# End of the bidirectional scan: take-up of y per PSUM bank, norm weights applied ahead, single-tile start of the output projection

### Which function is being tuned?

```python
y_x, _, _ = ssd_bidir(xs_x, B_x, C_x, dt_x, ...)          # forward and backward scan, 12 heads of 64
# mixer_output:
y = y + xs.reshape(b, L, SSD_HEADS, SSD_HEAD_DIM) * d_skip[:, None]
y = y.reshape(b, L, SSD_WIDTH).astype(xs.dtype)           # 768 channels
y = rms_norm_2(y * jax.nn.silu(z), g_ssd)                 # mean of squares over the 768 channels
return jnp.concatenate([fourier_mix(u_f), y], axis=-1) @ w_out    # 256 + 768 channels -> 1024
```

### What does the change do?

Three parts. (1) The last scan step signals after each PSUM bank, and VectorE takes up y bank by bank; the low part of the two Fourier tiles is made before step e = 3 instead of after it. (2) ScalarE multiplies the gated tiles by the norm's weights into a new tile `zg`, right behind the squares, so that normalising is a plain multiply by `r2`. (3) The normalised tiles go in groups of 1, 1, 2, 2 instead of 2, 2, 2, and the projection takes tiles 2 and 3 of slabs 0 and 1 first, then tiles 4 to 7 of slab 0 and slab 1, then slabs 2 and 3.

```diff
@@ -58,6 +58,8 @@
 BLOCK2_0 = DEPTH * LAYER_SLABS
 NF3 = 3 * DEPTH
 OUT_PIECES = ((0, slice(0, D)), (1, slice(0, D // 2)), (1, slice(D // 2, D)))
+NORMED = ((0, 1), (1, 1), (2, 2), (4, 2))
+YCAT_LO = {0: 1, 2: 2, 3: 3, 4: 4, 6: 5}
 SUMS2 = (1, 2, 3, 5, 6)
 SUM_AT = {0: (0, D, S), 1: (3, 768, S), 2: (3, D, S), 4: (1, D, ST)}
 N_ADA = 24
@@ -309,6 +311,7 @@
     pre = at("pre", [P, 3, S], F32, a0 + 4096)
     cex = at("cex", [P, 3, S], F32, a0 + 7168)
     zex = at("zex", [P, 2, S], F32, a0 + 10240)
+    zg = at("zg", [P, XC, S], F32, a0 + 4096)
     cb_t = at("cb_t", [P, NG, S], F32, a0 + 12288)
     b_t = at("b_t", [P, NG, S], F32, a0 + 12288)
     hstate = at("hstate", [P, 2, 2, 768], F32, c0)
@@ -1072,10 +1075,12 @@
         for j in range(XC // 2):
             act.wait_ge(y_gated, j + 1)
             act.activation(sq[:, 2 * j:2 * j + 2, :], z_t[:, 2 * j:2 * j + 2, :], ACT.Square).then_inc(sq2_ready, 1)
+            for m in (2 * j, 2 * j + 1):
+                act.activation(zg[:, m, :], z_t[:, m, :], ACT.Identity, scale=vec2("g_ssd")[:, m:m + 1])
         rsqrt2(1)
-        for j in range(1, 4):
-            act.wait_ge(y_normed, j)
-            act.activation(hhi[:, 2 * j:2 * j + 2, :], z_t[:, 2 * j - 2:2 * j, :], ACT.Copy).then_inc(ycat_hi_ready, 1)
+        for j, (m, n) in enumerate(NORMED):
+            act.wait_ge(y_normed, j + 1)
+            act.activation(hhi[:, 2 + m:2 + m + n, :], zg[:, m:m + n, :], ACT.Copy).then_inc(ycat_hi_ready, 1)
         cut_hi(b2 + FFN30)
 
         def out_gate(k, src):
@@ -1724,7 +1729,8 @@
                 out = ps[64 * (h % 2):64 * (h % 2) + 64, h // 4, (h // 2 % 2) * S + tt * P:(h // 2 % 2) * S + (tt + 1) * P]
                 ins = pe.matmul(out, xdt[:, tt, d, 64 * h:64 * h + 64], seg[e][:, h, :], start=False, stop=(d == 1),
                                 skip_group_check=True)
-            return ins
+                if e == 3 and h % 4 == 3:
+                    ins.then_inc(y_done, 1)
 
         carried(0)
         pe.wait_ge(uz_evac, 8)
@@ -1739,15 +1745,15 @@
         carried(3)
         within(2)
         turned(3)
-        within(3).then_inc(y_done, 1)
+        within(3)
 
         def wout(q, first, last):
 
             slot = weights(b2 + WOUT20 + q) if first == 0 else PLACE[b2 + WOUT20 + q] % NS
             for c in range(2):
                 for k in range(first, last):
-                    if q == 0 and c == 0 and k % 2 == 0:
-                        pe.wait_ge(ycat_lo_ready, k // 2 + 1)
+                    if q == 0 and c == 0 and k in YCAT_LO:
+                        pe.wait_ge(ycat_lo_ready, YCAT_LO[k])
                     ins = block3(out_tile(2 * q + c), slot, c * KT + k, hhi[:, k, :], hlo[:, k, :],
                                  start=(k == 0 and (c == 0 or q == 3)), stop=(k == KT - 1), skip=True)
                 if q == 3 and c == 0 and last == KT:
@@ -1760,9 +1766,12 @@
         sums2(1, XC, 3, sq[:, :, :], [5, 6, 7])
         wout(2, 0, 2)
         wout(3, 0, 2)
-        for q in range(4):
-            wout(q, 2, KT)
-
+        wout(0, 2, 4)
+        wout(1, 2, 4)
+        wout(0, 4, KT)
+        wout(1, 4, KT)
+        wout(2, 2, KT)
+        wout(3, 2, KT)
 
         three = ((3, sq), (1, mix_gsq), (2, mix_xg))
 
@@ -2483,7 +2492,14 @@
                 tail_x[:, 48 + 12 * e:60 + 12 * e].rearrange("p (b h) -> p b h", b=2).unsqueeze(3).to_broadcast([P, 2, 6, 64]),
                 ALU.mult).then_inc(yoff_ready, 1)
 
+        def ycat_low(j, first, src):
+            dve.wait_ge(ycat_hi_ready, j + 1)
+            k = slice(first, first + src.shape[1])
+            tt_(hlo[:, k, :], src, hhi[:, k, :].bitcast(F32), ALU.subtract).then_inc(ycat_lo_ready, 1)
+
         for e in range(4):
+            if e == 3:
+                ycat_low(0, 0, u_t[:, :, :])
             carried_scale(e)
             within_weights(e)
             if e == 0:
@@ -2492,13 +2508,8 @@
             if e == 1:
                 z_clamp(2)
 
-        def ycat_low(j, src):
-            dve.wait_ge(ycat_hi_ready, j + 1)
-            tt_(hlo[:, 2 * j:2 * j + 2, :], src, hhi[:, 2 * j:2 * j + 2, :].bitcast(F32), ALU.subtract).then_inc(ycat_lo_ready, 1)
-
-        ycat_low(0, u_t[:, :, :])
-        dve.wait_ge(y_done, 1)
         for j in range(XC // 2):
+            dve.wait_ge(y_done, j + 1)
             for m in (2 * j, 2 * j + 1):
                 ins = dve.scalar_tensor_tensor(xs_t[:, m, :], xs_t[:, m, :], vec2("d_skip")[:, m:m + 1],
                                                ps_flat[:, m * S:(m + 1) * S], ALU.mult, ALU.add)
@@ -2508,14 +2519,26 @@
             tt_(y2, y2, xs_t[:, 2 * j:2 * j + 2, :], ALU.mult).then_inc(y_gated, 1)
         dve.wait_ge(y_gated, XC // 2)
         norm2(1, 3, 768)
-        for j in range(XC // 2):
-            for m in (2 * j, 2 * j + 1):
-                ins = dve.scalar_tensor_tensor(z_t[:, m, :], z_t[:, m, :], vec2("g_ssd")[:, m:m + 1],
-                                               r2[:, :], ALU.mult, ALU.mult)
-            ins.then_inc(y_normed, 1)
-            if j >= 1:
-                ycat_low(j, z_t[:, 2 * j - 2:2 * j, :])
-        ycat_low(XC // 2, z_t[:, XC - 2:XC, :])
+
+        def y_norm(j):
+
+            m, n = NORMED[j]
+            y = zg[:, m:m + n, :]
+            tt_(y, y, r2[:, :].unsqueeze(1).to_broadcast([P, n, S]), ALU.mult).then_inc(y_normed, 1)
+
+        def y_low(j):
+
+            m, n = NORMED[j]
+            ycat_low(j + 1, 2 + m, zg[:, m:m + n, :])
+
+        y_norm(0)
+        y_norm(1)
+        y_low(0)
+        y_low(1)
+        y_norm(2)
+        y_norm(3)
+        y_low(2)
+        y_low(3)
 
         pair = "p a b -> p (a b)"
```

### What did one profiled run look like?

How to read it: one execution, slowest core, us unless ns; L and a number is a source line. 1 busy time by engine, 2 the same in 40 slices (tenths; PEclk the granted TensorE clock), 3 DMA queues, 4 the chain that set the end, 5 groups by cost and what they waited for, 6 DMA issues and landing times.

```text
span 1638.3 us, 29853 instructions
## 1 busy us (share of the span) xinstructions
PE 1619.6 (99%) x13128; PEld 1555.0 (95%) x13128; DVE 1296.0 (79%) x1459; ACT 921.0 (56%) x1087; POOL 205.4 (13%) x122
## 2 busy tenths in 40 slices
PE   9999999999999999999999999999999999999998
PEld 8999978999999999999987899999999988899998
DVE  7888878678789887997878678885898598796655
ACT  6554655675464455545556685464565557454544
POOL 1000100000140001200100000032323358400000
PEclk9999999999999999999999999999999999999999
DMA  7667654434556665767754434555554434145551
GB/s 289 224 261 280 243 186 173 146 138 176 210 211 245 251 248 197 268 254 260 272 183 178 146 138 159 193 214 185 200 189 175 153 107 150 58 146 185 205 182 76
DMA packets 47520, 317.56 MB, mean 194 GB/s; under 512 B 5280, under 2 KB 8096, under 8 KB 9888
## 3 DMA queue, kind: packets, MB, share of 16 engines
q1 hardware_dynamic: 47248, 315.64, 53.0%
q10 hardware_dynamic: 144, 0.02, 0.0%
HBM read 314.60 MB, written 1.05 MB: 193 GB/s over the span
## 4 chain that ended last, share of the span: by engine, by line
PE 90%; DVE 7%; ACT 2%; issue 1%; DMA 1%; SPq 0%; DVEq 0%; ACTq 0%
PE ps L1160 25%; PE ps L1161 25%; PE ps L1162 25%; PE ps L1353 3%; PE ps L1355 3%; PE ps L1354 3%; DVE wlo L1818 2%; PE ps L1367 1%; DVE pre L2417 1%; PE ps L1378 1%; DVE dA_rows L1818 1%; DVE tmp L1818 1%; DMA raw<-in_w_dram 1%; DVE qkA L1818 1%; PE ps L1574 0%
## 5 line engine op out<-in xcount | busy, mean ns | idle before, releaser
L1818 DVE TENSOR_TENSOR wlo<-raw,whi 128x2048 fp32r<-128x2048 f32 (+1 forms) x256 | 584.3, 2291 | 100.0 <-ACT whi L646 96.2
L646 ACT ACTIVATE whi<-raw 128x2048 fp32r<-128x2048 f32 (+1 forms) x264 | 500.2, 1906 | 220.3 <-DMA raw<-in_w_dram 219.5
L1160 PE MATMUL ps<-h1hi,whi 128*128 128x256 f32 x1792 | 501.9, 280 | 2.1 <-DVE wlo L1818 2.1
L1162 PE MATMUL ps<-h1lo,whi 128*128 128x256 f32 x1792 | 498.4, 278 | 0.0
L1161 PE MATMUL ps<-h1hi,wlo 128*128 128x256 f32 x1792 | 498.4, 278 | 0.0
L1160 PEld LDWEIGHTS ps<-h1hi,whi 128*128 128x128 f32 x1792 | 337.9, 189 | 5.5 <-issue 2.2
L1162 PEld LDWEIGHTS ps<-h1lo,whi 128*128 128x128 f32 x1792 | 338.6, 189 | 0.0
L1161 PEld LDWEIGHTS ps<-h1hi,wlo 128*128 128x128 f32 x1792 | 337.7, 188 | 0.0
L1160 PE MATMUL ps<-hid_hi,whi 128*128 128x256 f32 x880 | 244.7, 278 | 0.0
L1161 PE MATMUL ps<-hid_hi,wlo 128*128 128x256 f32 x880 | 244.0, 277 | 0.0
L1162 PE MATMUL ps<-hid_lo,whi 128*128 128x256 f32 x880 | 244.0, 277 | 0.0
(11 more groups left out here) (364 smaller groups left out, 2622.2 us busy)
## 6 DMA issues: line engine op xcount, KB each, us to landing
raw<-in_w_dram SPq DMA_DIRECT2D x288, 1024.0 KB, 4.8
raw<-in_w_dram SPq DMA_DIRECT2D x8, 256.0 KB, 5.2
c_rows<-in_c_rows_dram SPq DMA_DIRECT2D x2, 1024.0 KB, 10.1
relbias<-in_relbias_dram SPq DMA_DIRECT2D x2, 1024.0 KB, 8.4
pv<-in_pv_dram SPq DMA_DIRECT2D x2, 641.0 KB, 8.5
xT<-in_x_dram SPq DMA_DIRECT2D x4, 256.0 KB, 4.6
raw<-in_w_dram SPq DMA_DIRECT2D x2, 512.0 KB, 6.8
ctxT<-in_ctx_dram SPq DMA_DIRECT2D x1, 1024.0 KB, 6.9
```

The lines of the kernel that those rows point to most:

```text
L646: act.activation(whi[:, slot, c], raw[:, slot, c], ACT.Copy).then_inc(hi_done[slot], 1)
L1160: pe.matmul(out, w_hi, hi, start=start, stop=False, skip_group_check=skip)
L1162: return pe.matmul(out, w_hi, lo, start=False, stop=stop, skip_group_check=skip)
L1818: return dve.tensor_tensor(out, a, b, op)
```

### How fast was the old version?

| | |
|---|---|
| time, median of 3 runs | 1639.49 us (1636.51 to 1640.14) |
| time of the profiled execution | 1640.27 us |
| its span in the trace | 1638.3 us |
| TensorE matmul busy | 1619.6 us, 99% |
| VectorE busy | 1296.0 us, 79% |
| ScalarE busy | 921.0 us, 56% |
| GpSimd busy | 205.4 us, 13% |
| granted TensorE clock, 1404 to 1436 us | 1.00 |

### Did it help?

Run time stayed within half a per cent, down by 0.22%.

| | before | after |
|---|---|---|
| time, median (22 runs each) | 1639.14 us | 1634.49 us |
| ratio after / before | | 0.9978, 95% interval 0.9970 to 0.9985 |
| profiled execution | 1640.27 us | 1634.22 us |
| its span | 1638.3 us | 1632.1 us |
| TensorE matmul busy | 1619.6 us | 1615.2 us |

By the ratio the gain is 3.6 us (1639.14 x 0.0022), between 2.5 and 4.9 us. I had forecast 1.6 us, with 1635.7 us as the lower end of the range.

The account below looks back on a forecast made before the run. TensorE was taken to bound the kernel, busy 99% of the span. Gaps of 2.7 us less 1.1 us of remaining waits gave a 1.6 us gain: 1637.8 us, 8 in 10 between 1635.7 and 1639.6.

Parts of the forecast that it names:

- feared overrun of the moved subtraction: Before the last carried scale: VectorE's 1.69 us Fourier subtraction overruns its 1.68 us wait; about 1 us lost net, 1640.5 us.
- From the norm's factor to TensorE's restart: Behind the scan: one tile's multiply (0.43), copy (0.42) and subtraction (0.43), with hand-offs about 1.45 us, where it took 2.37.
- the wait left at the restart: Before the first normalised tile: TensorE runs out of other work at 1415.73, restarts at 1416.7, so 1.0 us of waiting stays.
- The feed-forward stage behind kept the gain: After the projection: slabs 0 and 1 are released no later than before, so the 1.6 us gain is kept.
- the ceiling: TensorE at the scan's end: only three gaps, 0.38, 1.88 and 0.44 us, can be won, 2.7 us or 0.16% in all.
- the sum of 1.6 us: Total gain at the scan's end: 2.7 us of TensorE gaps less 1.1 us of waiting that stays.
- the gating and the squares: At the scan's end: VectorE gates and ScalarE squares about 1 us sooner, since the first PSUM bank is released earlier.
- The restart's pause: TensorE's 1.88 us gap before the first normalised tile, of which 1.0 us was to stay.
- The second stall: TensorE's 0.44 us gap before the third normalised tile, of which perhaps 0.1 us was to stay.
- the sums: Channel sums at the scan's end: the 0.38 us gap before the last pair closes, so they come 0.38 us earlier.

### Why the prediction missed, and what it got right

**Main cause of the gain.** From the last step of the scan through the output projection TensorE loses 2.63 us less to waiting: from its first matmul of the last scan step to ScalarE's read of the output's channel sums the kernel took 31.51 us before and 28.88 us after, in each of two traces on either side to within 0.01 us. Holding TensorE's restart back in the changed kernel until all six tiles were split, with nothing else altered, made that stretch 33.93 us and took the whole gain away (ratio 1.0010, 0.9995 to 1.0024, against 0.9978 for the change). These 2.63 us are shown; the time gained more, 3.6 us by the ratio, and what makes up the rest is open (below).

**Right: how each part of the change acts on TensorE's waits.** Releasing y bank by bank, with the Fourier tiles' low part moved into VectorE's wait, shortened the way to the restart by 0.88 us when it was put into the old kernel alone (11.88 us instead of 12.76). The single tiles, the weights applied ahead and the new order gave 1.78 us of the stretch without it, and that kernel took 1636.67 us against 1638.36. The feared overrun of the moved subtraction did not come: it took 1.34 us and VectorE still waited 0.42 us behind it. From the norm's factor to TensorE's restart I had counted one multiply, one copy and one subtraction of a single tile with hand-offs, 1.45 us, instead of 2.37: it took 1.42 us, and the wait left at the restart reads 0.94 us, where I had said 1.0. The feed-forward stage behind kept the gain: from the end of the stretch to the end of the program it was 201.56 us before and 201.53 after.

**Wrong: the ceiling, "only the gaps in its rows can be won ... 2.7 us in all", and so the sum of 1.6 us.** The step that failed is the size of the waits. They were read from the idle brackets of the timeline (the pause that it notes before an instruction), and these are too small. A matmul of 256 columns is recorded as 0.281 us long, though in a stream the next starts 0.118 us after it. A bracket begins where the record ends, so up to 0.16 us of each lost pause is hidden, and a shorter pause shows no bracket at all. From the start of the last matmul ahead of the channel sums to the start of the second behind them it took 3.73 us before (1409.51 to 1413.23) and 2.85 after (1405.96 to 1408.81), 0.88 us won where the bracket said 0.38: the second pair had waited too, inside a group that the timeline shows as one. I had the gating and the squares come about 1 us sooner and still let the norm's factor come only 0.38 us sooner; it came 0.88 us sooner, counted from the last scan step's first matmul. The restart's pause fell from 2.16 to 1.22 us, 0.94 won, where I had 0.9. The second stall, 0.44 us by its bracket, was 0.60 from start to start, and the matmul behind each stall comes 0.22 us after it instead of 0.11; with that the six matmuls from the restart on took 0.81 us instead of 1.39, and the rest of the projection another 0.2 less. Together 0.88 + 0.94 + 0.58 + 0.21 = 2.61 us; the term that was mis-sized most is the sums, the next the second stall, of which I left 0.1 us though none remained. The Trainium skill, page "Perfetto Trace Analysis", section "Tensor Engine Instruction (MATMUL, LD_WEIGHTS)", says that the profiler estimates a matmul's end from the instruction's size and does not observe it. These traces agree: matmuls recorded as 0.281 us long start 0.118 us apart, and here the modelled ends made every bracket too short.

**Wrong: the range.** I had forecast 1637.8 us, with a lower end of 1635.7; the 22 runs have 1634.49. Of the 3.3 us between forecast and result 0.35 are the starting point (1639.49 us from three runs, 1639.14 from 22) and 1.0 the waits sized too small. With those two put right the sum is 1636.5 us, still inside the range. The other 2 us, by the medians, lie outside the stretch as two traces of each kernel show it, where the forecast put nothing: it held that only the waits there could be won. To a gain above 0.2% I had given 0.13, and the ratio is 0.22%.

**What stays open.** The ratio gives 3.6 us (2.5 to 4.9) and the medians 4.65 us, the stretch 2.63. The interval holds 2.63, at its edge; a repeat of the changed kernel over five runs gave a ratio of 0.9957 (0.9942 to 0.9971), which does not (4.5 us by the medians). One explanation is a steady surplus of some 2 us elsewhere in the changed program. The kernel with the restart held back does not exclude it: its stretch was 2.4 us longer than before, so its ratio should be 1.0015 without such a surplus and 1.0003 with it, and both lie in 0.9995 to 1.0024. One thing speaks for it: between 515 and 550 us, far ahead of the change, all three traces with the whole change (the changed kernel twice, and once with its restart held back) hold 311 or 312 matmuls and the five others, two of the kernel before among them, 299 or 300, at the same instructions and a granted clock of 1.00; from 508 to 674 us that is 1.8 us or more. Another explanation is that other executions lose more in the old stretch than its two traces show: a pause there can be followed by the slower pitch or, as in the held-back kernel, by a lower clock, and the changed kernel has fewer and shorter pauses. One or two traces of each kernel cannot count how often, and neither explanation is shown. That the last scan step started 3.54 us earlier in the changed kernel's trace can't be booked as gain in full: with y released bank by bank in the old kernel and nothing else it started just as early (1401.71 us), and that kernel took 1638.41 us against 1638.36.

### What carries over to other kernels?

Measure a wait of TensorE from start to start against the pitch of the stream around it, and compare two stretches by their end points, not by the idle brackets. When an operand is handed over in smaller pieces, order the consumer so that the first pieces feed as much work as possible: here the same early pieces were worth 1.4 us less of stall with the new order of slabs. A gain of two or three microseconds in a kernel of this length shows in the stretch at once, here to 0.01 us in two traces of either kernel, as long as the pitch behind it is the same (a slower pitch added 0.6 us in two of the other traces); in the time it took 22 runs of each kernel, and even these leave 2.5 to 4.9 us.

### What did the runs show of the hardware?

TensorE's stream of split matmuls has two pitches, 0.113 and 0.118 us, at a granted clock of 1.00. In these traces it changes mostly at an interruption (a wait or another form of matmul; 47 of the 50 changes in the trace of the kernel before) and can then hold for long: in the kernel with the old order of slabs the whole last feed-forward ran at the slower one, 851 matmuls in 100 us where the kernel before has 885, and its profiled execution took 1643.68 us against a median of 1638.02. First that kernel's windows view, then that of the kernel before:

```profile
1500.00:1600.00 100.00, 100.00 (x851) 100.00 (x850) 60.09 (x55) 46.64 (x41) 0.00 (x0) 1.00 0.51 183
```

```profile
1500.00:1600.00 100.00, 100.00 (x885) 100.00 (x884) 63.93 (x56) 50.54 (x45) 0.00 (x0) 1.00 0.55 198
```

In such a stage that is 4% of the time, more than many small changes are worth; what decides between the two is not shown here.

A wait of 1.88 us left the granted clock at 1.00; one of 3.86 us was followed by 0.50, 1.2 GHz, from about 1417 us on, and the clock was back at 1.00 by 1422 us. The Trainium skill, page "TensorE: Matmul & The Clock Gate", part 1, says that the array's clock follows how busy TensorE has recently been, at 1.2 or 2.4 GHz; this trace agrees. An added wait of 2.9 us so became a stretch 5.05 us longer than the changed kernel's.

The length of one wait does not settle it. In three of the eight traces (the changed kernel, the one with the take-up undone, the repeat of the kernel before) the granted clock also fell to 0.50, between 1322 and 1328 us, soon after a wait of 0.87 to 1.04 us; in the kernel with the restart held back a wait of 1.21 us at the same place left it at 1.00. The changed kernel's timeline and windows view:

```profile
1321.93 0.63 PE L1648 MATMUL ps<-ident,xs_t 128*128 128x128 f32 x4 [0.87 <-ACT u_t L1063]
```

```profile
1324.00:1326.00 2.00, 2.00 (x12) 2.00 (x11) 1.89 (x5) 0.53 (x2) 2.00 (x1) 0.52 0.00 0
```
